# The first norm's weight as a per-partition scale behind the transposes, and first products in order of k

## The edit

The weight of the first norm is no longer loaded as a broadcast of 512 KB. It comes as eight rows of 128 values on ScalarE's queue, is turned by TensorE in the middle of the warming transposes and kept as gcol, a column for each k. The normalised x leaves out the weight; where the transposes are read out of PSUM, each k on its own (256 columns, both token tiles), gcol scales it, on ScalarE for hT_hi and on VectorE for hT_lo. x is loaded in four halves; the first half of each token tile is squared on ScalarE and the second on VectorE with eps added there, and the normalising is shared in the same way. Chunk 0 is loaded and split in three pieces (512, 512 and 1024 columns). Its products go k by k over both feature tiles (banks of conv_in), the products with w_lo behind each half; chunk 1 starts with the products of w_hi and waits for w_lo behind them. The warming transposes are 23, not 32. The later norms keep their form, with other semaphore counts.

```diff
-WARM = 32
+WARM = 23
+PIECES = (0, 512, 1024, CH)
...
+        gain_rows = pT[0:KT, 1, 256:384]
...
+        xT = [pa[:, 0, 0:S], pp[:, 1, 0:S], pp[:, 2, 0:S], pp[:, 3, 0:S],
+              pa[:, 2, 0:S], pa[:, 3, 0:S], pa[:, 2, S:2 * S], pa[:, 3, S:2 * S]]
+
+        def conv_in(c, f):
+            if c == 0 and f == 1:
+                return pa[:, 1, 0:S]
+            return pp[:, c, f * S:(f + 1) * S]
...
                 if c == 0:
-                    sp.dma_start(as_source(w_raw[:, 0, 0:CH // 2], src), src[:, 0:4]).then_inc(first_half_loaded, 16)
-                    sp.dma_start(as_source(w_raw[:, 0, CH // 2:CH], src), src[:, 4:8]).then_inc(chunk_loaded[0], 16)
+                    for n, loaded in enumerate((*piece_loaded, chunk_loaded[0])):
+                        part = slice(PIECES[n], PIECES[n + 1])
+                        sp.dma_start(as_source(w_raw[:, 0, part], src), src[:, PIECES[n] // 256:PIECES[n + 1] // 256]
+                                     ).then_inc(loaded, 16)
...
-            sp.dma_start(x_t[:, 0], x_d[:, 0]).then_inc(x_loaded[0], 16)
-            sp.dma_start(x_t[:, 1], x_d[:, 1]).then_inc(x_loaded[1], 16)
-            sp.dma_start(gain_mix, mix_norm_g[0:1, :].to_broadcast([P, D])).then_inc(gmix_loaded, 16)
+            for t in range(T):
+                for h in range(2):
+                    sp.dma_start(x_t[:, t, HALVES[h]], x_d[:, t, HALVES[h]]).then_inc(x_loaded[t][h], 16)
...
-                rsqrt(t)
-
-            pool.wait_ge(first_half_hi, 1)
-            nc.gpsimd.tensor_tensor(w_lo[:, 0, 0:CH // 2], w_raw[:, 0, 0:CH // 2],
-                                    w_hi[:, 0, 0:CH // 2].bitcast(F32), ALU.subtract).then_inc(first_half_lo, 1)
+                pool.wait_ge(square_act, t + 1)
+                pool.wait_ge(square_dve, t + 1)
+                link(nc.gpsimd.tensor_tensor(meansq[:, t:t + 1], meansq[:, t:t + 1], sumsq[:, 2 * t:2 * t + 1],
+                                             ALU.add))
+                nc.gpsimd.tensor_tensor(rstd[:, t:t + 1], meansq[:, t:t + 1], minus_half[:, 0:1],
+                                        ALU.pow).then_inc(rstd_done, 1)
+
+            for n in range(2):
+                part = slice(PIECES[n], PIECES[n + 1])
+                pool.wait_ge(piece_hi[n], 1)
+                nc.gpsimd.tensor_tensor(w_lo[:, 0, part], w_raw[:, 0, part], w_hi[:, 0, part].bitcast(F32),
+                                        ALU.subtract).then_inc(piece_lo, 1)
...
+            def norm_half0(t):
+
+                act.wait_ge(rstd_done, t + 1)
+                nc.scalar.activation(rb_t[:, t, HALVES[0]], x_t[:, t, HALVES[0]], ACT.Copy, scale=rstd[:, t:t + 1]
+                                     ).then_inc(half0_normed, 1)
+
+            def xT_hi(k):
+
+                act.wait_ge(turned, k + 1)
+                if k in (4, 5):
+                    act.wait_ge(turned, k + 3)
+                if k in (6, 7):
+                    act.wait_ge(hT_lo_set, k - 1)
+                nc.scalar.activation(hT_hi[:, k, :], xT[k], ACT.Copy, scale=gcol[:, k:k + 1]).then_inc(hT_hi_set, 1)
+
+            act.dma_start(gain_rows, mix_norm_g.rearrange("a (k p) -> (a k) p", p=P)).then_inc(gain_loaded, 16)
             act.wait_ge(squares_warm, 1)
             nc.scalar.activation(sinv[:, 0:8], minus_half[:, :], ACT.Square)
             for t in range(T):
-                square(t, 0, x_loaded[t], 16)
-                square(t, 1, x_loaded[t], 16)
-
-            turn_hi(0, 0, (pa[:, 0, :], pa[:, 1, :]), (0,))
-            act.wait_ge(first_half_loaded, 16)
-            nc.scalar.activation(w_hi[:, 0, 0:CH // 2], w_raw[:, 0, 0:CH // 2], ACT.Copy).then_inc(first_half_hi, 1)
-            turn_hi(0, 0, (pa[:, 0, :], pa[:, 1, :]), (1,))
-            turn_hi(1, 1, (pp[:, 2, :], pp[:, 3, :]))
+                act.wait_ge(x_loaded[t][0], 16)
+                if t:
+                    act.wait_ge(square_act, 1)
+                nc.scalar.activation(o_sb[:, 0:512], x_t[:, t, HALVES[0]], ACT.Square, scale=D ** -0.5,
+                                     accum_out=sumsq[:, 2 * t:2 * t + 1]).then_inc(square_act, 1)
+            norm_half0(0)
+            act.wait_ge(piece_loaded[0], 16)
+            nc.scalar.activation(w_hi[:, 0, 0:512], w_raw[:, 0, 0:512], ACT.Copy).then_inc(piece_hi[0], 1)
+            norm_half0(1)
+            act.wait_ge(gcol_set, 1)
+            for k in range(4):
+                xT_hi(k)
             act.wait_ge(chunk_loaded[0], 16)
             nc.scalar.activation(w_hi[:, 0, CH // 2:CH], w_raw[:, 0, CH // 2:CH], ACT.Copy).then_inc(hi_ready, 1)
+            for k in range(4, KT):
...
+                xT_hi(k)
...
+            def xT_lo(k):
+
+                dve.wait_ge(hT_hi_set, k + 1)
+                nc.vector.scalar_tensor_tensor(out=hT_lo[:, k, :], in0=xT[k], scalar=gcol[:, k:k + 1],
+                                               in1=hT_hi[:, k, :].bitcast(F32), op0=ALU.mult, op1=ALU.subtract
+                                               ).then_inc(hT_lo_set, 1)
+
+            dve.wait_ge(gain_turned, 1)
+            nc.vector.tensor_copy(gcol[:, :], pp[:, 1, 0:KT]).then_inc(gcol_set, 1)
+            for t in range(T):
+                dve.wait_ge(x_loaded[t][1], 16)
+                if t:
+                    dve.wait_ge(square_dve, 1)
+                nc.vector.tensor_tensor_reduce(
+                    out=o_sb[:, 512:1024], in0=x_t[:, t, HALVES[1]], in1=x_t[:, t, HALVES[1]], scale=1.0 / D,
+                    scalar=EPS, op0=ALU.mult, op1=ALU.add, accum_out=meansq[:, t:t + 1]).then_inc(square_dve, 1)
+            for t in range(T):
+                dve.wait_ge(rstd_done, t + 1)
+                nc.vector.tensor_scalar(rb_t[:, t, HALVES[1]], x_t[:, t, HALVES[1]], rstd[:, t:t + 1], None,
+                                        ALU.mult).then_inc(half1_normed, 1)
+            dve.wait_ge(piece_loaded[1], 16)
+            nc.vector.tensor_copy(w_hi[:, 0, 512:1024], w_raw[:, 0, 512:1024]).then_inc(piece_hi[1], 1)
+            dve.wait_ge(gcol_set, 1)
+            for k in range(KT):
+                xT_lo(k)
...
+            def early(c, f, w_part, x_part, k):
+                return mm(conv_in(c, f), w_part[:, c, k * 256 + f * P:k * 256 + (f + 1) * P], x_part[:, k, :],
+                          start=(k == 0 and w_part is w_hi and x_part is hT_hi),
+                          stop=(k == KT - 1 and w_part is w_lo))
+
+            def both_tiles(w_part, x_part, k):
+                early(0, 0, w_part, x_part, k)
+                return early(0, 1, w_part, x_part, k)
...
-            for _ in range(WARM):
+            for n in range(WARM):
+                if n == WARM // 2:
+                    pe.wait_ge(gain_loaded, 16)
+                    nc.tensor.transpose(pp[:, 1, 0:KT], gain_rows, ident[0:KT, 0:KT]).then_inc(gain_turned, 1)
                 nc.tensor.transpose(pp[:, 0, 0:P], ident[:, :], ident[:, :])
-            turn(rb_t[:, 0], (pa[:, 0, :], pa[:, 1, :]), 0)
-            turn(rb_t[:, 1], (pp[:, 2, :], pp[:, 3, :]), 2)
-            pe.wait_ge(vec_loaded, 32)
-            nc.tensor.transpose(pp[:, 1, 0:36], vec_rows, ident[0:36, 0:36]).then_inc(vec_turned, 1)
+            pe.wait_ge(gcol_set, 1)
+            for t in range(T):
+                for k in range(KT):
+                    if k in (0, 4):
+                        pe.wait_ge((half0_normed, half1_normed)[k // 4], t + 1)
+                    ins = nc.tensor.transpose(xT[k][:, t * P:(t + 1) * P], rb_t[:, t, k * P:(k + 1) * P], ident[:, :])
+                    if t == 1:
+                        ins.then_inc(turned, 1)
...
-                if c:
+                if c >= 2:
                     pe.wait_ge(lo_ready, c + 1)
                 if c == 0:
-
-                    hh, hl, lh = (w_hi, hT_hi), (w_hi, hT_lo), (w_lo, hT_hi)
-                    order = ((hh, 0), (hl, 0), (hh, 1), (hl, 1), (lh, 1), (lh, 0))
+                    for half in range(2):
+                        for k in range(4 * half, 4 * half + 4):
+                            if k in (0, 2):
+                                pe.wait_ge(piece_hi[k // 2], 1)
+                            elif k == 4:
+                                pe.wait_ge(hi_ready, 1)
+                            pe.wait_ge(hT_hi_set, k + 1)
+                            both_tiles(w_hi, hT_hi, k)
+                            pe.wait_ge(hT_lo_set, k + 1)
+                            both_tiles(w_hi, hT_lo, k)
+                        if half:
+                            pe.wait_ge(vec_loaded, 32)
+                            nc.tensor.transpose(pp[:, 1, 0:36], vec_rows, ident[0:36, 0:36]).then_inc(vec_turned, 1)
+                        for k in range(4 * half, 4 * half + 4):
+                            if k in (0, 2):
+                                pe.wait_ge(piece_lo, k // 2 + 1)
+                            elif k == 4:
+                                pe.wait_ge(lo_ready, 1)
+                            ins = both_tiles(w_lo, hT_hi, k)
```

(101 more changed lines are left out.)

## The computation

```python
def rms_norm(x, g):
    xf = x.astype(jnp.float32)
    y = xf * lax.rsqrt(jnp.mean(xf * xf, axis=-1, keepdims=True) + NORM_EPS)
    return (y * g.astype(jnp.float32)).astype(x.dtype)
...
        h = rms_norm(x, mix_norm_g[layer])
        proj = h @ w_in[layer]
        (q_a, k_a, v_a, q_m, k_m, v_m, o_m, i_m, f_m, g_a, g_m) = jnp.split(proj, split_points, axis=-1)
...
        qk_m = jax.nn.silu(causal_depthwise_conv(jnp.concatenate([q_m, k_m], axis=-1), conv_qk[layer]))
...
        x = x + merged @ w_o[layer]
        h = rms_norm(x, ffn_norm_g[layer])
        x = x + (jax.nn.silu(h @ w_ffn_gate[layer]) * (h @ w_ffn_up[layer])) @ w_ffn_down[layer]
    return rms_norm(x, final_norm_g)
```

## Where the time went without the edit

| | |
|---|---|
| time, median of 3 runs | 396.37 us (395.75 to 396.7) |
| the profiled execution | 395.73 us, span 393.5 us |
| TensorE busy | 382.9 us (97%) |
| VectorE busy | 240.0 us (61%) |
| ScalarE busy | 198.3 us (50%) |
| share of TensorE in the chain that ended last | 93% |
| share of the load of the first norm's weight in that chain | 1% |
| granted clock, mean | 0.994 |

### One profiled run, no edit

How to read it: one execution, slowest core, us unless ns; L and a number is a source line. 1 busy time by engine, 2 the same in 40 slices (tenths; PEclk the granted TensorE clock), 3 DMA queues, 4 the chain that set the end, 5 groups by cost and what they waited for, 6 DMA issues and landing times.

```text
span 393.5 us, 5344 instructions
## 1 busy us (share of the span) xinstructions
PE 382.9 (97%) x2109; PEld 328.1 (83%) x2109; DVE 240.0 (61%) x304; ACT 198.3 (50%) x244; POOL 36.8 (9%) x47
## 2 busy tenths in 40 slices
PE   7999999999999999999999999999999999999992
PEld 7899998777888888887878888888888888888881
DVE  2788867748529577569458573735648366473224
ACT  5772995554675546063347472552726437163023
POOL 3897010000000010000110000000000000000002
PEclk9999999999999999999999999999999999999997
DMA  8996276753544489627235747548284572930002
GB/s 273 323 316 215 61 236 222 257 191 112 179 136 157 171 316 320 212 90 237 102 107 169 259 155 273 160 161 273 66 300 137 183 248 77 314 107 0 0 0 107
DMA packets 48520, 71.06 MB, mean 181 GB/s; under 512 B 2260, under 2 KB 33016, under 8 KB 48504
## 3 DMA queue, kind: packets, MB, share of 16 engines
q1 hardware_dynamic: 48360, 70.57, 53.8%
q10 hardware_dynamic: 144, 0.26, 0.2%
HBM read 69.78 MB, written 1.05 MB: 180 GB/s over the span
## 4 chain that ended last, share of the span: by engine, by line
PE 93%; ACT 2%; DVE 2%; DMA 1%; issue 0%; SPq 0%; POOLq 0%; POOL 0%; ACTq 0%
PE pa L1026 19%; PE pp L1035 13%; PE pp L1036 13%; PE pp L1037 13%; PE pa L1028 10%; PE pp L1015 4%; PE pp L1016 3%; PE pp L1017 3%; PE pa L1035 2%; PE pa L1037 2%; PE pa L1036 2%; PE pp L1175 2%; DMA v_att<-in_mix_norm_g 1%; PE pa L1295 1%; PE pa L1293 1%; PE pa L1294 1%
## 5 line engine op out<-in xcount | busy, mean ns | idle before, releaser
L671 DVE TENSOR_TENSOR w_lo<-w_raw,w_hi 128x2048 fp32r<-128x2048 f32 x38 | 86.4, 2285 | 37.9 <-ACT w_hi L408 37.9
L408 ACT ACTIVATE w_hi<-w_raw 128x2048 fp32r<-128x2048 f32 x38 | 72.8, 1918 | 28.2 <-PE pp L1037 15.1
L1026 PE MATMUL pa<-hT,w_hi 128*128 128x512 f32 x320 | 79.9, 392 | 0.0
L1026 PEld LDWEIGHTS pa<-hT,w_hi 128*128 128x128 f32 x320 | 58.2, 189 | 10.8
L971 DVE TENSOR_TENSOR w_lo<-w_raw,w_hi 128x2048 fp32r<-128x2048 f32 x24 | 53.6, 2287 | 8.9 <-ACT w_hi L637 8.9
L1035 PE MATMUL pp<-w_hi,hT 128*128 128x512 f32 x128 | 51.2, 400 | 0.0
L1037 PE MATMUL pp<-w_lo,hT 128*128 128x512 f32 x128 | 49.9, 390 | 0.0
L1036 PE MATMUL pp<-w_hi,hT 128*128 128x512 f32 x128 | 49.9, 390 | 0.0
L1028 PEld LDWEIGHTS pa<-hT,w_lo 128*128 128x128 f32 x320 | 43.7, 190 | 3.1
L1028 PE MATMUL pa<-hT,w_lo 128*128 128x256 f32 x320 | 44.6, 282 | 0.0
L637 ACT ACTIVATE w_hi<-w_raw 128x2048 fp32r<-128x2048 f32 x24 | 44.1, 1900 | 0.0
(11 more groups left out here) (192 smaller groups left out, 513.1 us busy)
## 6 DMA issues: line engine op xcount, KB each, us to landing
w_raw<-in_w_in SPq DMA_DIRECT2D x21, 1024.0 KB, 5.2
w_raw<-in_w_ffn_gate SPq DMA_DIRECT2D x11, 1024.0 KB, 5.4
w_raw<-in_w_ffn_up SPq DMA_DIRECT2D x11, 1024.0 KB, 6.2
w_raw<-in_w_ffn_down SPq DMA_DIRECT2D x11, 1024.0 KB, 6.7
w_raw<-in_w_o SPq DMA_DIRECT2D x4, 1024.0 KB, 6.1
w_raw<-in_w_out_attn SPq DMA_DIRECT2D x2, 1024.0 KB, 4.9
w_raw<-in_w_out_mlstm SPq DMA_DIRECT2D x2, 1024.0 KB, 5.1
x_sb<-in_x SPq DMA_DIRECT2D x2, 512.0 KB, 3.8
```

Of the source, the lines that this page charges most:

```text
L408: nc.scalar.activation(w_hi[:, slot_of(c), :], w_raw[:, c % RAW, :], ACT.Copy).then_inc(hi_ready, 1)
L671: nc.vector.tensor_tensor(w_lo[:, slot_of(c), :], w_raw[:, c % RAW, :], w_hi[:, slot_of(c), :].bitcast(F32), ALU.subtract).then_inc(lo_rea ...
L1026: mm(banks[:, f, :], w_hi[:, s, w[k]], hT[:, k], start=(k == 0), stop=False)
```

## On the chip

About level: a run takes 0.3% less time than it did.

| | before | changed |
|---|---|---|
| first comparison, median (range) | 396.7 us (395.75 to 396.91) | 395.24 us (394.01 to 396.37) |
| ratio | | 0.997, 95% interval 0.9955 to 0.9984 |
| changed kernel run once more, median | 396.17 us | 394.71 us |
| ratio | | 0.9963, interval 0.995 to 0.9977 |
| the profiled executions | 395.73 us, span 393.5 us | 395.16 us, span 393.1 us |

The change makes the kernel 0.3% faster, 1.46 us in either comparison. The forecast was about 3 us (393.6 us, range 392.5 to 395.1 us); 395.24 us lies just above that range.

The account below looks back on a forecast made before the run. TensorE was taken to wait for its first operands, then to be the bound. 9.0 + 6.2 + 5.7 = 20.9 us puts the gate products 3.0 us earlier; less 0.2 us given back, 393.6 us, range 392.5 to 395.1 us.

Parts of the forecast that it names:

- The freed 0.5 MB: Load queue at the start: the change takes out 0.5 MB, 1.6 us at 334 GB/s, so chunk 1's load lands 1.6 us earlier.
- The second reciprocal root at 7.5 us: Norm of x at the start: with squares shared by two engines, the second root comes at 7.5 us, before at 7.82 us.
- forecast of 9.0 us: Start of TensorE's first product: near 9.0 us, 2.5 us earlier, through one transpose and a 256-column read replacing wide ones.
- The first two chunks in 11.9 us: TensorE from first product to gate products: 6.2 us for the first chunk with some gaps, 5.7 us for the second.
- chunk 1's rounded part is no limit: Second weight chunk: its rounded part is there at about 14.2 us, before it is asked for.
- Give-back of 0.2 us in the following chunks: Chunks after the first two: VectorE's backlog may give a little of the gain back, 0.2 us taken off.
- The way to the other side: Fewer warming transposes: TensorE idles, clock halves for the first chunk, kernel ends near 399.2 us; slower was given 0.04.
- the forecast's 3.0 us at the gate products: End of the second chunk's products, where gate products begin: 20.9 us instead of 23.89 us, 3.0 us earlier.

## Review

### Why the prediction was partly right and its size wrong

**What makes the kernel faster, and by half of the forecast.** TensorE gets its first operands earlier, as forecast, but by less: the first product starts at 11.03 us instead of 11.51 us, the gate products behind the first two chunks at 23.06 us instead of 23.89 us, and the median falls by 1.46 us (396.7 to 395.24 us; 396.17 to 394.71 us when it was run once more) where 2.8 us were forecast. The main cause of the shortfall, as the traces show it, is that x, now loaded in four quarters, arrives late; the second is that the next load of a weight buffer starts late and costs TensorE 0.7 us further on. The freed 0.5 MB is a necessary part of the gain: with the broadcast load of the norm's weight alone put back the kernel took 397.47 us against 394.71 us, slower than the kernel before (396.17 us), because the first weight piece was there at 10.38 us instead of 7.80 us and ScalarE, which rounds it between its two half norms, held TensorE up behind it. Part of that cost is a fall of TensorE's clock, told below.

**The second reciprocal root at 7.5 us: mis-sized, it ended at 9.05 us.** This is the term that failed most. The forecast shared the squares between two engines and said nothing of x's arrival, which it so took as unchanged. But the change also loads x in four quarters. The last one was there at 7.26 us (7.08 us in a second profile); with two loads of 512 KB and nothing else changed the whole second tile was there at 5.58 us, the root at 7.61 us, close to the forecast, and the first product came at 9.67 us instead of 11.03 us. That is 1.55 us of the 2.03 us by which the first product missed its forecast of 9.0 us; the other 0.48 us lie behind the root, where norm, transposes and the first read took 1.98 us and 1.5 us were forecast. With 0.13 us more in the first two chunks, that is why the gate products began at 23.06 us and not at 20.9 us.

**The first two chunks in 11.9 us: right.** From the first product to the gate products it was 12.03 us (23.06 - 11.03); before it took 12.38 us. The first chunk took 6.38 us (6.2 us forecast) and the second 5.65 us (5.7 us). That the new order, k by k, is what saves the 0.35 us was not tried by itself. The forecast that chunk 1's rounded part is no limit held too, though it was ready at 16.46 us and not at 14.2 us: the chunk had landed, but ScalarE came to it only at 14.55 us, behind its eight small reads. TensorE asked for it at 17.41 us.

**Give-back of 0.2 us in the following chunks: mis-sized, it was 0.7 us.** The forecast named VectorE's backlog but not what makes it. Eight small subtracts, in place of four wide ones, now stand ahead of the subtract that frees raw buffer 0. They start 0.86 us later (10.87 and 10.01 us), are 3.50 us of work and not 2.65 us, and wait 0.88 us in between for ScalarE. So the freeing subtract ended at 16.31 us and not 14.06 us; the buffer's next load, chunk 3, was read at 22.86 us instead of 20.08 us; VectorE's chain ran 1.36 us later, and TensorE waited 0.72 us at the seventh chunk. With half of that load issued as soon as its half of the buffer was free, chunk 3 was read at 20.80 us, the wait was gone and the kernel took 394.05 us against 394.71 us.

**An early gain does not reach the end by itself.** x in two loads alone gave 394.63 us, next to nothing less than 394.71 us. Against the second profile of the changed kernel its first product came 1.18 us earlier, its gate products 0.69 us and its last matmul 0.52 us; the stretch behind the last matmul then took 0.4 us more, and no run shows why. With chunk 3's load in halves too the kernel took 393.81 us, and with the second half norm also moved ahead of ScalarE's wait for the weight piece 393.28 us, 2.83 us below the kernel before (396.11 us in that comparison). In the profile of this last one the gate products and the last matmul both lead the kernel before by 2.3 us. So most of the forecast's 3.0 us at the gate products was there to be had, but only with edits that the forecast did not contain; as written the change yields half. That 2.83 us comes so near to the forecast is in part chance.

**The way to the other side did not occur, but exists.** The forecast feared that fewer warming transposes let the clock fall. In the changed kernel the granted clock is 1.00 in every stretch from 0 to 50 us; after the warming transposes TensorE never waits more than 0.81 us in one piece there. In the profile of the kernel with x in two loads and chunk 3's load in halves TensorE waited 1.31 us in one piece, and the clock stayed at 1.00 there too. Where the broadcast load was put back, TensorE idled for 2.4 us in one piece, the granted clock fell in the course of it and was 0.50 (1.2 GHz) from 10 to 16 us, which made the first sixteen products 1.36 us longer. The Trainium skill ("TensorE: Matmul & The Clock Gate", the section "What's actually happening") says that the array's clock is gated by recent activity, 1.2 GHz when idle and 2.4 GHz when busy; the trace of this kernel agrees.

**Open.** The traces show a lead of 0.1 us (first profile) and 0.4 us (second) at the last matmul and some 0.4 us more behind it, together less than the medians' 1.46 us; the profile of the kernel before was of a short execution (395.73 us, median 396.17 us). What shortens the stretch behind the last matmul, about 7.1 us in the four profiles with x in four loads and 7.4 to 7.5 us in the four with x in two, is not known. No run takes out the scale by column or the order k by k alone. Why splitting x delays its last quarter was not isolated: the four loads are also issued over 1.8 us instead of 0.9 us.

### What to carry to other kernels

When a load is taken out of a queue, list everything that the same edit does to the loads beside it: their number, and which operation gives back the buffer that the next load waits for. Follow each buffer from its last reader to the load behind it and on to the next engine that could run late; a gain at the start is worth only as much as the slack at the next meeting point. And in an engine's program order, put no wait for a far transfer ahead of work that is ready and that others need.

### What the runs showed of the hardware

- **VectorE and GpSimd share something.** The same half norm on VectorE (128x512, f32) took 0.48 us and 1.48 us in the changed kernel. The long one lay beside GpSimd's subtract:

```profile
7.88 0.48 DVE L859 TENSOR_SCALAR region_b<-x_sb,rstd 128x512 f32<-128x512 f32 x1
...
9.01 1.27 POOL L385 TENSOR_TENSOR w_lo<-w_raw,w_hi 128x512 fp32r<-128x512 f32 x1
...
9.08 1.48 DVE L859 TENSOR_SCALAR region_b<-x_sb,rstd 128x512 f32<-128x512 f32 x1 [0.72 <-POOL rstd L379]
```

  The two rows of L859 are the same operation. GpSimd's subtract ended at 10.28 us, VectorE's half norm at 10.56 us, 0.28 us behind it. In the kernel with the broadcast load put back, where GpSimd was idle at that time, the same one took 0.48 us at 9.28 us. The Trainium skill ("SBUF — State Buffer", the section "SBUF: two separate sides") says that GpSimd and those VectorE instructions that need both of its ports share one pair of ports to SBUF as an exclusive lock, held for a whole instruction; the rows agree. It cost little here: from the end of ScalarE's first read of the transposes to the first product it took 0.27 us, and 0.15 us in the kernel with x in two loads, whose half norm took 0.49 us.
- **How a load is split can move its landing by about 1 us or more.** The same 1 MB of x was complete by 5.48 to 5.63 us in the four profiles with two loads of 512 KB, and at 6.56 to 7.45 us in the four with four loads of 256 KB.
- **Landings vary between executions.** The first weight piece was there at 8.71 us in one profile and by 7.34 us in another with the same loads ahead of it.
